# Two raw weight units parked in the third pair of split buffers, and a home in the row buffers

### What does this kernel compute?

```python
D_MODEL, SEQ, DEC_BATCH, HG_HEADS, HG_DK, LRU_W, D_FF = 1024, 512, 8, 8, 128, 1024, 2816
xn = _rmsnorm(x, n_mix_pre)
q, fp, iv, og, lx, ly, ga, gb = jnp.split(xn @ w_in, idx, axis=-1)      # eight of 1024 columns
f = lbh + (1.0 - lbh) * sigmoid(fp); logf, kk, qh = log(f), 1.0 - f, silu(q)
o, S_new = _hgrn2(qh, kk, iv, logf, S0, chunk)                           # matrix state per head
o = o * rsqrt(mean(o * o) + EPS) * hg_onorm * silu(og)
out_a = o @ w_pa
xc, cbuf_new = _causal_conv(lx, cbuf, conv_w, conv_b)
h, h_last = _rglru(xc, gate(xc, wa, ba), gate(xc, wx, bx), log_lambda, h0, fresh)
out_b = (gelu(ly) * h) @ w_pb
x = x + _rmsnorm((sigmoid(ga) * out_a + sigmoid(gb) * out_b) @ w_o, n_mix_post)
gate, up = jnp.split(_rmsnorm(x, n_ffn_pre) @ w_fi, 2, axis=-1)
x = x + _rmsnorm((silu(gate) * up) @ w_fo, n_ffn_post)
```

### What was edited?

Before, units 12 and 13 were loaded to the ring's raw buffers and split to pairs of their own during the main units. Now they are loaded to the two buffers of the third pair (allocated as one piece, `spare`) as soon as unit 8, the pair's last main unit, is used; unit 12 lies in the low buffer, unit 13 in the high one. Unit 11 is therefore split to the first pair, after unit 9 is used; unit 12 to the second, after unit 10; and unit 13 inside the third, its high part into the low buffer once unit 12's low part is made, and its low part over its own raw data, so that high and low are traded for this unit. The splits move: unit 11 from slot 10 to slot 12, unit 12 from slot 12 to slot 14, unit 13 from slot 14 to slot 15, where unit 14 also is. The raw buffers that units 12 and 13 took go to units 14 to 16. The places made free later shift by one unit (17 and 18 instead of 16 and 17), 8 KB a partition of row buffers in `late` are a new home for unit 19 and again till unit 26, and the load of the sample states (`shg_in`, 1 MB) is issued behind unit 19 instead of behind unit 16. ScalarE's squares of the attention output now also wait for the low part of unit 26.

```diff
-NEW_PLACES = {U_Q + 4: PLACE_LRU[0], U_Q + 5: PLACE_WINDOW, U_OG + 7: PLACE_VALUES, U_PA + 1: PLACE_LRU[1],
+PLACE_LOW, PLACE_HIGH, PLACE_ROWS = RAWS + 7, RAWS + 8, RAWS + 9
+NEW_PLACES = {U_Q: PLACE_LOW, U_Q + 1: PLACE_HIGH, U_Q + 5: PLACE_LRU[0], U_Q + 6: PLACE_WINDOW, U_Q + 7: PLACE_ROWS,
+              U_OG + 7: PLACE_VALUES, U_PA + 1: PLACE_LRU[1],
               U_PA + 2: PLACE_QUERIES}
-WINDOW_LAST = U_PB + 3
+LAST_IN = {PLACE_WINDOW: U_PB + 3, PLACE_ROWS: U_GB + 2}
...
-        if u not in NEW_PLACES and ring[0][0] == PLACE_WINDOW and u > WINDOW_LAST:
+        while u not in NEW_PLACES and u > LAST_IN.get(ring[0][0], NU):
             ring.pop(0)
         place, before = (NEW_PLACES[u], None) if u in NEW_PLACES else ring.pop(0)
         out.append((place, before))
-        ring.append((place, u))
+        if place not in (PLACE_LOW, PLACE_HIGH):
+            ring.append((place, u))
...
+TWO_PARTS = (U_Q - 1, U_Q)
+TRADED = U_Q + 1
+MAIN_SPLITS = {0: (6,), 2: (7,), 4: (8,), 6: (9,), 8: (10,), 12: (U_Q - 1,), 14: (U_Q,), 15: (U_Q + 1, U_Q + 2)}
+
+def part_of(u):
+    return u % PARTS if u < U_Q - 1 else (u + 1) % PARTS
+
+def part_before(u):
+    return u - PARTS + (u in TWO_PARTS)
...
+            if s == PLACE_LOW:
+                return spare[:, UNITW:2 * UNITW]
+            if s == PLACE_HIGH:
+                return spare[:, 0:UNITW]
+            if s == PLACE_ROWS:
+                return late[:, 6 * D:8 * D]
...
+        def split_halves(u):
+            p = part_of(u)
+            h, l = (whs, wls) if p == PARTS - 1 else (wh[:, p], wl[:, p])
+            return (l, h) if u == TRADED else (h, l)
...
-                elif place == PLACE_WINDOW:
+                elif place in (PLACE_LOW, PLACE_HIGH):
+                    used(eng, U_Q - 4)
+                elif place in (PLACE_WINDOW, PLACE_ROWS):
                     used(eng, U_Q - 1)
...
-                if u == U_Q + 4:
+                if u == U_Q + 7:
                     eng.wait_ge(E("gates_done"), KT)
                     eng.dma_start(SS, shg_in).then_inc(E("ss_in"), 16)
...
-                    used(eng, u - PARTS)
+                    used(eng, part_before(u))
+                if u == TRADED:
+                    eng.wait_ge(E(f"lo_ready{part_of(U_Q)}"), low_count(U_Q))
...
             def out_squares():
                 eng.wait_ge(E("o_done"), 1)
+                eng.wait_ge(E(f"lo_ready{part_of(ROWS_ENDS)}"), low_count(ROWS_ENDS))
...
             for i in range(SLOTS):
-                if i % 2 == 0:
-                    high(U_MAIN + i // 2 + 2)
+                for u in MAIN_SPLITS.get(i, ()):
+                    if u < U_Q + 2:
+                        high(u)
                 slot(i)
...
-                if i % 2 == 0 and i < SLOTS or i == SLOTS - 1:
-                    low(U_MAIN + (i + 1) // 2 + 2)
+                for u in MAIN_SPLITS.get(i, ()):
+                    low(u)
```

More of the change, by code:

```diff
@@ L95, in _raw_places @@
         out.append((place, before))
-        ring.append((place, u))
+        if place not in (PLACE_LOW, PLACE_HIGH):
+            ring.append((place, u))
     return out
 RAW_PLACES = _raw_places()
-WINDOW_ENDS = max(u for u in range(NU) if RAW_PLACES[u][0] == PLACE_WINDOW)
+WINDOW_ENDS, ROWS_ENDS = (max(u for u in range(NU) if RAW_PLACES[u][0] == p) for p in (PLACE_WINDOW, PLACE_ROWS))
+TWO_PARTS = (U_Q - 1, U_Q)
[5 more added lines that the diff above has]
+    return u - PARTS + (u in TWO_PARTS)
 def raw_uses(u):
@@ L119, in low_count @@
 def low_count(u):
-    return 2 * (u // PARTS + 1) + (2 if u % PARTS == 0 else 0)
+    return sum(2 if v else len(FIRST_PIECES) for v in range(u + 1) if part_of(v) == part_of(u))
 def lru_block(i):
@@ L175, in decoder @@
         raw = sb("raw", [P, RAWS, UNITW])
-        wh = sb("wh", [P, PARTS, UNITW], F32R)
-        wl = sb("wl", [P, PARTS, UNITW], F32R)
+        wh = sb("wh", [P, PARTS - 1, UNITW], F32R)
+        wl = sb("wl", [P, PARTS - 1, UNITW], F32R)
+        with nc.sbuf_tensor("whs", [P, UNITW], F32R) as whs, nc.sbuf_tensor("wls", [P, UNITW], F32R) as wls:
+            whs, wls = whs[:, :], wls[:, :]
+        spare = sb("spare", [P, 2 * UNITW])
         with nc.sbuf_tensor("xgh", [P, KT, SEQ], F32R) as xgh, nc.sbuf_tensor("xgl", [P, KT, SEQ], F32R) as xgl, \
@@ L295, in raw_in @@
             eng.wait_ge(E(f"raw_in{RAW_PLACES[u][0]}"), 16 * raw_uses(u))
+        def split_halves(u):
+            p = part_of(u)
+            h, l = (whs, wls) if p == PARTS - 1 else (wh[:, p], wl[:, p])
+            return (l, h) if u == TRADED else (h, l)
         def make_low(eng, u, c0, c1):
-            return eng.tensor_tensor(wl[:, u % PARTS, c0:c1], raw_unit(u)[:, c0:c1], wh[:, u % PARTS, c0:c1].bitcast(F32), SUB)
+            h, l = split_halves(u)
+            return eng.tensor_tensor(l[:, c0:c1], raw_unit(u)[:, c0:c1], h[:, c0:c1].bitcast(F32), SUB)
         def used(eng, u):
@@ L356, in unit @@
                 if before is not None:
-                    eng.wait_ge(E(f"lo_ready{before % PARTS}"), low_count(before))
+                    eng.wait_ge(E(f"lo_ready{part_of(before)}"), low_count(before))
                 elif place in PLACE_LRU:
                     eng.wait_ge(E("scan_done"), KT - 2 * (place == PLACE_LRU[0]))
-                elif place == PLACE_WINDOW:
+                elif place in (PLACE_LOW, PLACE_HIGH):
+                    used(eng, U_Q - 4)
+                elif place in (PLACE_WINDOW, PLACE_ROWS):
                     used(eng, U_Q - 1)
@@ L414, in low @@
                     eng.wait_ge(E("hi_ready"), high_count(u, 0))
-                    make_low(eng, u, 0, pool_cols(u)).then_inc(E(f"lo_ready{u % PARTS}"), 1)
+                    make_low(eng, u, 0, pool_cols(u)).then_inc(E(f"lo_ready{part_of(u)}"), 1)
             eng.memset(xp[:, 0:CW - 1], 0.0).then_inc(E("xp_zeroed"), 1)
@@ L496, in high_piece @@
             def high_piece(u, c0, c1):
-                act(wh[:, u % PARTS, c0:c1], raw_unit(u)[:, c0:c1], AF.Copy).then_inc(E("hi_ready"), 1)
+                act(split_halves(u)[0][:, c0:c1], raw_unit(u)[:, c0:c1], AF.Copy).then_inc(E("hi_ready"), 1)
             def high(u):
@@ L838, in low @@
                 if not pool_cols(u):
-                    o.then_inc(E(f"lo_ready{u % PARTS}"), 1)
+                    o.then_inc(E(f"lo_ready{part_of(u)}"), 1)
                 eng.wait_ge(E("hi_ready"), high_count(u, 1))
-                make_low(eng, u, c2, c3).then_inc(E(f"lo_ready{u % PARTS}"), 1)
+                make_low(eng, u, c2, c3).then_inc(E(f"lo_ready{part_of(u)}"), 1)
             L0, L1, ll = prm[:, LB:LB + NH], prm[:, LB + NH:LB + 2 * NH], prm[:, LL:LL + NH]
@@ L1100, in branch_b @@
                 if hf == 0:
-                    eng.wait_ge(E(f"lo_ready{WINDOW_ENDS % PARTS}"), low_count(WINDOW_ENDS))
+                    eng.wait_ge(E(f"lo_ready{part_of(WINDOW_ENDS)}"), low_count(WINDOW_ENDS))
                 stt(row_half(MM, hf), row_half(GBT, hf), 1.0, banks[hf][0:M], ADD, MUL).then_inc(E(f"row_free{hf}"), 1)
@@ L1241, in unit_in @@
                 if u:
-                    eng.wait_ge(E(f"lo_ready{u % PARTS}"), low_count(u))
-                return wh[:, u % PARTS], wl[:, u % PARTS]
+                    eng.wait_ge(E(f"lo_ready{part_of(u)}"), low_count(u))
+                return split_halves(u)
             def end_unit(o):
```

### What does the profiler show before the change?

One profiled execution on the slowest core, in us unless ns is written; L12 is line 12 of the kernel. 1 busy time (PEld: TensorE's weight loads), 2 busy tenths in 40 slices (PEclk: granted clock), 3 DMA queues, 4 the chain that ended last, 5 costly groups with the idle time before them and its releaser, 6 DMA issues.

```text
span 398.8 us, 5033 instructions; the slowest of 8 cores (393.8 to 398.8 us)
## 1 busy us (share of the span) xinstructions
PE 371.3 (93%) x1792; PEld 263.0 (66%) x1792; DVE 326.3 (82%) x498; ACT 264.9 (66%) x368; POOL 81.7 (20%) x106
## 2 busy tenths in 40 slices
PE   1979999999999999998879999699989999999993
PEld 1858888888888888865556658366555656565662
DVE  2789226679989799699799999689979999898983
ACT  4764433485375575277897895867779877778781
POOL 0008101100102002019454253266410000000010
PEclk9989999999999999999998999899998999999999
DMA  7994633203202311379999995999996999999961
GB/s 178 330 310 161 210 107 106 106 2 105 106 2 106 107 21 84 107 198 313 331 335 321 344 329 192 313 316 316 329 339 200 291 317 358 332 339 342 341 282 33
DMA packets 14643, 89.31 MB, mean 224 GB/s; under 512 B 1982, under 2 KB 2366, under 8 KB 4378
## 3 DMA queue, kind: packets, MB, share of 16 engines
q1 hardware_dynamic: 13834, 85.50, 64.2%
q0 software_dynamic: 784, 3.49, 2.7%
HBM read 87.08 MB, written 1.90 MB: 223 GB/s over the span
## 4 chain that ended last, share of the span: by engine, by line
PE 76%; DMA 8%; DVE 6%; ACT 5%; issue 3%; SPq 2%; DVEq 0%; ACTq 0%
PE bank L1367 29%; PE bank L1307 22%; DMA raw<-in_wts 8%; PE gra L1515 8%; PE bank L1252 3%; ACT wh L497 3%; PE gra L1252 3%; PE gix L1252 3%; DVE wl L298 3%; PE gra L1345 2%; PE gix L1345 2%; PE bank L1332 1%; SPq L371 1%; PE gra L1422 1%; ACT conv_mem L676 1%
## 5 line engine op out<-in xcount | busy, mean ns | idle before, releaser
L298 DVE TENSOR_TENSOR wl<-raw,wh 128x1024 fp32r<-128x1024 f32 (+2 forms) x88 | 102.4, 1199 | 28.9 <-ACT wh L497 28.6
L497 ACT ACTIVATE wh<-raw 128x1024 fp32r<-128x1024 f32 (+1 forms) x88 | 86.6, 1031 | 45.4 <-PE bank L1307 22.7
L1367 PE MATMUL bank<-wh,turned 128*66 128x512 f32 x272 | 87.6, 404 | 3.9 <-issue 3.0
L1367 PEld LDWEIGHTS bank<-wh,turned 128*66 128x66 f32 x272 | 37.5, 140 | 29.6 <-issue 6.4
L1367 PE MATMUL bank<-wl,turned 128*66 128x512 f32 x136 | 54.5, 401 | 0.0
L1307 PE MATMUL bank<-xgh,wh 128*128 128x512 f32 x128 | 52.2, 408 | 0.0
L1307 PE MATMUL bank<-xgh,wl 128*128 128x512 f32 x128 | 49.9, 390 | 0.0
L1307 PE MATMUL bank<-xgl,wh 128*128 128x512 f32 x128 | 49.9, 390 | 0.0
L298 DVE TENSOR_TENSOR wl<-xt,wh 128x1024 fp32r<-128x1024 f32 (+1 forms) x32 | 38.3, 1229 | 1.9 <-ACT wh L497 1.7
L497 ACT ACTIVATE wh<-xt 128x1024 fp32r<-128x1024 f32 x32 | 32.1, 1050 | 7.4 <-PE bank L1367 5.9
L1367 PE MATMUL bank<-wh,xoh 128*66 128x512 f32 x80 | 33.2, 415 | 3.4 <-DVE wl L298 3.4
(11 more groups left out here) (242 smaller groups left out, 685.9 us busy)
## 6 DMA issues: line engine op xcount, KB each, us to landing
raw<-in_wts SPq DMA_DIRECT2D x42, 1024.0 KB, 11.1
xt<-in_wts SPq DMA_DIRECT2D x16, 1024.0 KB, 10.9
late<-in_wts SPq DMA_DIRECT2D x10, 1024.0 KB, 11.1
V<-in_wts SPq DMA_DIRECT2D x8, 1024.0 KB, 10.9
xt<-in_xt SPq DMA_DIRECT2D x8, 256.0 KB, 9.4
raw<-in_w SPq DMA_DIRECT2D x4, 256.0 KB, 8.0
gw<-in_gw SPq DMA_DIRECT2D x1, 1024.0 KB, 14.5
gw<-in_shg SPq DMA_DIRECT2D x1, 1024.0 KB, 7.2
```

The costliest lines, as they stand in the source:

```text
L298: return eng.tensor_tensor(wl[:, u % PARTS, c0:c1], raw_unit(u)[:, c0:c1], wh[:, u % PARTS, c0:c1].bitcast(F32), SUB)
L497: act(wh[:, u % PARTS, c0:c1], raw_unit(u)[:, c0:c1], AF.Copy).then_inc(E("hi_ready"), 1)
L1367: o = mm(bank[0:M], x[:, k], w[:, kk * width:(kk + 1) * width], start=start and kk == 0 and n == 0, stop=stop and kk == 3 and n == 2)
```

### What were the times without the change?

| | |
|---|---|
| time, median of 3 runs | 398.46 us (396.93 to 398.57) |
| the profiled execution's own time | 400.63 us |
| its span, slowest core (core 4) | 398.8 us |
| TensorE busy | 371.3 us (93%) |
| VectorE busy | 326.3 us (82%) |
| ScalarE busy | 264.9 us (66%) |
| GpSimd busy | 81.7 us (20%) |
| read from HBM, mean rate | 87.08 MB, 223 GB/s over the span |
| chain that ended last | PE 76%, DMA 8%, DVE 6%, ACT 5% |

### What did the forecast say?

TensorE was taken to bound the main units, then to starve behind crowded loads after about 168 us. A gain of 3.2 us less about 0.6 absorbed, 2.6 us, gave 395.8 us, between 393.0 and 399.2.

### Faster or slower?

New time over old: 0.9932, so faster.

The changed kernel took 395.23 us in the median of 8 runs (394.53 to 396.44), the kernel before 398.25 us beside it (8 runs, 396.9 to 399.47). The ratio is 0.9932, with a 95% interval of 0.9913 to 0.9951: 2 to 3.5 us faster.

A forecast was written before the change was run, and what follows sets the result against it.

The forecast's parts named there:

- One unit loaded early is worth up to 3.2 us, 2.6 us of it lasting: After the main units: loading one 1.05 MB unit before 168 us saves at most 3.2 us, 2.6 us after absorption.
- an estimate of 0.6 us: Part of the 3.2 us expected to be absorbed, with VectorE and ScalarE nearly full from 195 to 210 us.
- The idle time that shrinks is TensorE's: From 180 to 210 us, TensorE's 4.78 us of idle time can shrink by at most 3.2 us.
- The next unit takes the late one's place at about 191 us: After the main units: the awaited unit comes in ahead of the crowd; the one landing at about 191 us is the next.
- The later wait of 3.03 us moves but stays: Queue stands until the attention output is done; PE's 3.03 us wait there moves with the rest but does not vanish.
- The moved splits cost nothing: Later splits of units 11 to 13 in the main units: nothing counted; unit 11's has a slot and a half of slack.
- the slower outcome of about 401 us: Rival: units 12 to 14 crowd the last two slots, delaying row units and mixer; 401 us; slower by over 0.5%: 0.13.
- The new home in the row buffers adds little: After the main units: the new home adds little while transfers are saturated anyway; no separate size given.

### Why was the prediction right, and where it missed?

The main cause: with the change one more weight unit (unit 16, 1 MB) is in its raw buffer before the main units end, while the transfers are nearly idle. The units that follow therefore stand one place further ahead in the crowd of loads that starts there, at about 165 us on most cores, and ScalarE and VectorE no longer wait for units 18 and 19. ScalarE's waits for weights there fell from 2.86 us, the mean of eight cores, to 0, and the way from the last main matmul to the last matmul of the attention output from 79.35 to 76.8 us. The changed kernel with just this early load held back, and the sample states' load put back with it, has 2.70 us of waits again and a ratio of 1.0034 (1.0005 to 1.0064) to the kernel before. One core of the kernel before makes the same point unasked: core 5 happened to have no such wait, and its way was 77.5 us, where the changed kernel has 76.3 to 77.6.

Core by core the way follows the waits. Among the cores that were granted a clock of 1.00 all along it, in the two kernels and in the variants that were run, it was 76.3 to 76.4 us with no wait for weights or 0.3 us of it, 76.9 to 77.0 with 0.8 to 1.1, 77.8 and 78.4 with 2.1 and 2.2, 78.6 with 2.9, and 79.6 with 3.8.

- **One unit loaded early is worth up to 3.2 us, 2.6 us of it lasting: the size held, partly by luck.** 2.55 us came off the way, and the medians lie 3.0 us apart (398.25 and 395.23). But the size came from 1.05 MB at 325 GB/s, less an estimate of 0.6 us; what was removed was 2.86 us of load waits, which do not follow from the time of one transfer. And about 0.5 of the 2.55 us goes with the granted clock, which was lower on six cores before and on three after; at a clock of 1.00 in both, 2.1 us came off.
- **The idle time that shrinks is TensorE's: held, but the way there was seen in part.** On the cores at a clock of 1.00 TensorE idled 6.4 us on the way before and 4.3 us after, with 72.0 to 72.2 us of work in both. That ScalarE and VectorE are nearly full was given as a reason why some of the gain is absorbed; but their waits for the late units were the loss itself. On core 3 from 180 to 210 us VectorE was busy 26.86 us before; now it is busy all 30.00 and paces the stage: the chain that ended last begins on it, at 202.37 us.
- **The next unit takes the late one's place at about 191 us: this step failed.** No unit was late any more on any of the eight cores. On core 3 the late unit 19 had landed 19.5 us after its issue, at 188.4 us; the next one, unit 20, is now issued at 169.28, lands after 16.2 us, at 185.5, and is split only from 188.8 us on. (The 191 us were read on a core whose main units ended about 3 us later.) Two things that were not counted help the units behind 17: the sample states' load, which was moved behind unit 19, and its wait for the gates, which had held the queue until 167.05.
- **The order of the queue was left out of the sum.** Moving only the sample states' load behind unit 19 in the kernel before took 1.75 us off the way (ratio 0.9958, 0.9938 to 0.9978). The two halves do not add: with the early load, putting the sample states back in front of unit 18 changed nothing (way 76.85 us against 76.8). The wait ends once either brings the units in, except for 0.81 us that the order alone leaves, for unit 20. On core 3 of the kernel before the loads of units 17 and 18 were issued only at 167.42 us and later, behind the sample states' load and its wait for the gates, though unit 18's buffer had been empty since about 155 us and unit 17's place since the main units were over, at 165.3. By the Trainium skill (DMA: Bandwidth & Descriptors, Anatomy of one DMA — SWDGE (gpsimd) path) a semaphore is waited for by the issuing sequencer ahead of dispatch, not by the DMA engines. The trace agrees: these loads were held in the sync engine's queue, and were not yet issued.
- **The later wait of 3.03 us moves but stays: held.** It is 3.03 us in both traces, and all behind the attention output takes 151.1 us before and 151.2 after.
- **The moved splits cost nothing: held in the changed kernel, so the slower outcome of about 401 us, with units 12 to 14 crowded into the last two slots, did not come.** ScalarE does wait 1.4 us for VectorE's low part of unit 12 before it splits unit 13 in place. But the last main matmul starts no later than before (at 163.4 to 165.3 us, against 164.3 to 165.4 and one core at 167.8), and unit 17's low part begins 16.2 us behind it on core 3 in both kernels (181.06 less 164.9, 181.47 less 165.3). With the early load held back the changed kernel was a little slower than the kernel before (1.0034) although its way was 0.8 us shorter; why is open.
- **The new home in the row buffers adds little: held.** Without it the way was 77.1 us and the ratio 0.9929 (0.9895 to 0.9963).

One thing the prediction did not ask: whether parking raw data in split buffers is needed for the early load. For the way it is not. In the kernel before one raw buffer stood empty from about 155 us, since the queue held unit 16 for a place that came free at 162. With places 16 and 17 only given to 17 and 18 instead, and the sample states behind unit 17, no load waits were left and the way was 76.6 us; with the sample states behind unit 19 it was 77.1 us, the same as with parking and without the row home. The time of the whole kernel does not settle it: the ratios of the two were 0.9964 (0.9942 to 0.9987) and 0.9944 (0.9912 to 0.9976), against 0.9932 (0.9913 to 0.9951) for the change.

### What carries over to other kernels?

Where a stage that hardly loads is followed by one that loads at full rate, count which units are in when the stage turns, and look in the issuing queue for a free buffer standing behind a wait; giving the next unit the buffer that is free first can do what a new buffer does. Two remedies for one wait are not added: take each alone. And time lost at the turn is best read from the engine that is full behind it (here VectorE), with each core set to its own end of the stage before and set against cores of the same granted clock.

### What was not expected of the hardware?

The way from the last main matmul to the attention output has two levels, about 76.4 and 77.5 us, on 37 of the 40 cores of the five kernels that have no load waits, and they go with the granted clock: 1.00 or 0.93 from 195 to 220 us. In the kernel before with unit 16 loaded early by its place and the sample states behind unit 19, core 4 needed 76.4 us and held 1.00 (2.4 GHz) from 195 to 220 us:

```profile
core 4: us, PE busy (x) PEld busy (x) DVE busy (x) ACT busy (x) POOL busy (x), PEclk, DMA share, GB/s
195.00:205.00 10.00, 8.52 (x60) 5.41 (x58) 10.00 (x17) 9.93 (x16) 4.38 (x5) 1.00 0.99 326
205.00:220.00 15.00, 14.07 (x103) 8.97 (x101) 15.00 (x28) 12.18 (x15) 9.87 (x4) 1.00 1.00 328
```

Core 0 of the same run needed 77.6 us, with part of the stretch at 1.2 GHz:

```profile
core 0: us, PE busy (x) PEld busy (x) DVE busy (x) ACT busy (x) POOL busy (x), PEclk, DMA share, GB/s
195.00:205.00 10.00, 8.52 (x57) 5.37 (x56) 10.00 (x18) 9.93 (x15) 4.75 (x5) 0.92 1.01 330
205.00:220.00 15.00, 15.00 (x102) 9.45 (x100) 14.44 (x26) 11.22 (x14) 6.94 (x4) 0.94 0.98 319
```

What TensorE did before the clock fell does not tell the two apart: from 180 to 195 us it was busy 15.00 of 15 us at 1.00 on both, from 195 to 200 us 5.00 of 5 us at 1.00, and from 200 to 205 us 3.52 of 5 us, at 1.00 on core 4 and 0.84 on core 0. Why it fell on the one is not shown. The number of cores at the lower level went from one to five of eight in the five kernels; at 1.1 us each, differences under about 0.5 us in the mean way say nothing here.
